# Prompt attention of a hybrid decoder layer: heads in pairs, one of either key group, each score product on one half of the array's rows

## The edit

The padded copies go: `KT` holds both groups' keys in their own 64 rows, `KCG` and the memsets go, and one copy replaces two. Each score product takes 64 rows, the lower or the upper half by group. The units of a branch come in the order of heads 0, 4, 1, 5, 2, 6, 3, 7. TensorE now issues two units at a time: both score products, both masks, both transposes (of the pair before), both value products (of the pair before that). VectorE's and ScalarE's loops are as they were.

```diff
--- before.py
+++ after.py
@@ -1270,8 +1270,7 @@
     bk, cb, ident, MIX = v['bk'], v['cb'], v['ident'], v['MIX']
     QT = sb(scope, "QT", [P, 2, R, SEQ])
 
-    KT = sb(scope, "KT", [P, G, 2, SEQ])
-    KCG = sb(scope, "KCG", [P, G, 32])
+    KT = sb(scope, "KT", [P, 2, SEQ])
     KC = sb(scope, "KCp", [P, 32])
     VC = sb(scope, "VCp", [P, 1, P])
     early = scope.enter_context(ExitStack())
@@ -1285,7 +1284,7 @@
         cp = Compress(v, 2, PG, RP, XT, HT, HS, KC, VC)
         pe = Steps(pe_s, ["T0", "T1", "H0", "C0", "H1", "C1"] + [f"{x}{t}" for t in range(4) for x in ("Tq", "Tr", "Tk")])
         act = Steps(act_s, ["X0", "X1", "HT0", "HS0", "HT1", "HS1"] + [f"Tr{t}" for t in range(4)])
-        dve = Steps(dve_s, ["z1", "z2", "z3", "R0", "R1", "A0", "C0", "k0", "k1", "A1", "C1"] + [f"{x}{t}" for t in range(4) for x in ("Tq", "Tk", "Tl")])
+        dve = Steps(dve_s, ["z1", "R0", "R1", "A0", "C0", "A1", "C1"] + [f"{x}{t}" for t in range(4) for x in ("Tq", "Tk")])
 
         @block.sync
         def _(e):
@@ -1314,7 +1313,7 @@
                     mm = nc.tensor.transpose(bk(1, 4)[:, r, :], QRP[:, t, 1, r * P:(r + 1) * P], ident)
                 pe.done(e, f"Tr{t}", mm)
                 if t:
-                    dve.wait(e, f"Tl{t-1}")
+                    dve.wait(e, f"Tk{t-1}")
                 for i in range(2):
                     mm = nc.tensor.transpose(bk(2, 4)[:, i, :], U[t][:, NKV + 256 * (i + 1):NKV + 256 * (i + 1) + P], ident)
                 pe.done(e, f"Tk{t}", mm)
@@ -1333,25 +1332,19 @@
 
         @block.vector
         def _(e):
-            dve.done(e, "z1", nc.vector.memset(HS[:, :, :], 0.0))
-            dve.done(e, "z2", nc.vector.memset(KCG[:, :, :], 0.0))
-            dve.link(e, "z3", nc.vector.memset(KT[:, :, :, :], 0.0))
+            dve.link(e, "z1", nc.vector.memset(HS[:, :, :], 0.0))
             e.wait_ge(rows, 48)
             for i in range(2):
                 cp.side_by_side(e, dve, pe, i, i)
             cp.join(e, dve, act, pe, 0)
             cp.keep(e, dve, pe, 0)
-            dve.wait(e, "C0")
-            for g in range(G):
-                dve.done(e, f"k{g}", nc.vector.tensor_copy(KCG[g * HD:(g + 1) * HD, g, :], KC[g * HD:(g + 1) * HD, :]))
             cp.join(e, dve, act, pe, 1)
             cp.keep(e, dve, pe, 1)
             for t in range(4):
                 pe.wait(e, f"Tq{t}")
                 dve.done(e, f"Tq{t}", nc.vector.tensor_copy(QT[:, 0, :, t * P:(t + 1) * P], bk(0, 4)))
                 pe.wait(e, f"Tk{t}")
-                for g in range(G):
-                    dve.done(e, f"T{'kl'[g]}{t}", nc.vector.tensor_copy(KT[g * HD:(g + 1) * HD, g, :, t * P:(t + 1) * P], bk(2, 4)[g * HD:(g + 1) * HD, 0:2, :]))
+                dve.done(e, f"Tk{t}", nc.vector.tensor_copy(KT[:, :, t * P:(t + 1) * P], bk(2, 4)[:, 0:2, :]))
 
     early.close()
     DEEP = 4
@@ -1363,7 +1356,7 @@
     fac = sb(scope, "fac", [P, NH])
     T1 = sb(scope, "T1", [P, 512])
     NO = sb(scope, "NO", [P, 512])
-    units = [(qt, br, h) for qt in range(4) for br in range(3) for h in range(NH)]
+    units = [(qt, br, h) for qt in range(4) for br in range(3) for h in (0, 4, 1, 5, 2, 6, 3, 7)]
     NU = len(units)
     with stage(["score", "shift", "exped", "turned", "copied_dve", "copied_act", "used", "link_s", "merged"]) as \
             (block, (score, shift, exped, turned, copied_dve, copied_act, used, link_s, merged)):
@@ -1386,14 +1379,19 @@
         @block.tensor
         def _(e):
             def scores(u):
-                qt, br, h = units[u]
-                g, r, n = h // R, h % R, keys(u)
-                if u >= DEEP:
-                    e.wait_ge(exped, u - DEEP + 1)
-                kt = KCG[:, g, 0:n] if br == 0 else KT[:, g, br - 1, 0:n]
-                nc.tensor.matmul(sbank(u)[:, 0:n], QT[:, min(br, 1), r, qt * P:(qt + 1) * P], kt, start=True, stop=False)
-                m = cb('cmask', 32)[:, qt, 0:n] if br == 0 else cb('causal')
-                nc.tensor.matmul(sbank(u)[:, 0 if br == 0 else qt * P:n], cb('identb'), m, start=False, stop=True).then_inc(score, 1)
+                for w in (u, u + 1):
+                    qt, br, h = units[w]
+                    g, r, n = h // R, h % R, keys(w)
+                    o = g * HD
+                    if w >= DEEP:
+                        e.wait_ge(exped, w - DEEP + 1)
+                    kt = KC[o:o + HD, 0:n] if br == 0 else KT[o:o + HD, br - 1, 0:n]
+                    nc.tensor.matmul(sbank(w)[:, 0:n], QT[o:o + HD, min(br, 1), r, qt * P:(qt + 1) * P], kt, start=True, stop=False)
+                for w in (u, u + 1):
+                    qt, br, h = units[w]
+                    n = keys(w)
+                    m = cb('cmask', 32)[:, qt, 0:n] if br == 0 else cb('causal')
+                    nc.tensor.matmul(sbank(w)[:, 0 if br == 0 else qt * P:n], cb('identb'), m, start=False, stop=True).then_inc(score, 1)
 
             def turn(u):
                 n = keys(u)
@@ -1409,7 +1407,7 @@
                 qt, br, h = units[u]
                 g, n, q = h // R, keys(u), u // NH
                 e.wait_ge(copied[u % 2], u // 2 + 1)
-                if h == 0 and q >= 2:
+                if u % NH == 0 and q >= 2:
                     e.wait_ge(merged, q - 1)
                 for j in range(-(-n // P)):
                     m = min(P, n - j * P)
@@ -1417,12 +1415,14 @@
                     mm = nc.tensor.matmul(bk(4 + q % 2)[:, h * HD:(h + 1) * HD], PT[0:m, u % 2, j, :], vv, start=(j == 0), stop=(j == -(-n // P) - 1))
                 mm.then_inc(used, 1)
 
-            for u in range(NU + 3):
+            for u in range(0, NU + 4, 2):
                 if u < NU:
                     scores(u)
                 if 2 <= u < NU + 2:
                     turn(u - 2)
-                if u >= 3:
+                    turn(u - 1)
+                if u >= 4:
+                    values(u - 4)
                     values(u - 3)
 
         @block.scalar
```

## What the kernel has to compute

```python
SEQ = 512; HEAD_DIM = 64; NSA_HEADS = 8; NSA_KV_HEADS = 2; NSA_GROUP = 4
def _nsa_compressed(q, qpos, k_c, v_c):
    qg = q.reshape(B, T, NSA_KV_HEADS, NSA_GROUP, D)
    s = jnp.einsum('btgrd,bngd->btgrn', qg, k_c).astype(jnp.float32) * (HEAD_DIM ** -0.5)
    end = jnp.arange(nc) * CMP_STRIDE + (CMP_BLOCK - 1)
    mask = (end[None, :] <= qpos[:, None])[None, :, None, None, :]
    p = _masked_softmax(s, mask)
    o = jnp.einsum('btgrn,bngd->btgrd', p.astype(v_c.dtype), v_c).reshape(B, T, H, D)
...
def _window_attend(q, qpos, k, v, kpos):
    qg = q.reshape(B, Tq, NSA_KV_HEADS, NSA_GROUP, D)
    s = jnp.einsum('btgrd,blgd->btgrl', qg, k).astype(jnp.float32) * (HEAD_DIM ** -0.5)
...
    no = gate[:, :, 0] * o_cmp + gate[:, :, 1] * o_sel + gate[:, :, 2] * o_win
    no = no.reshape(B, T, NSA_WIDTH) * jax.nn.silu(pr['nsa_g'].astype(jnp.float32))
```

## The kernel as it stood

| | before |
|---|---|
| measured, median of 3 | 2726.25 us (2725.95 to 2731.45) |
| profiled execution | 2735.34 us, span 2733.7 us |
| TensorE busy (matmuls) | 2246.8 us, 82% |
| TensorE weight loads | 1672.6 us, 61% |
| VectorE busy | 1320.9 us, 48% |
| ScalarE busy | 729.2 us, 27% |
| GpSimd busy | 302.7 us, 11% |
| mean granted TensorE clock | 0.840 |

### One profiled run, no edit

How to read it: one execution, slowest core, us unless ns; L and a number is a source line. 1 busy time by engine, 2 the same in 40 slices (tenths; PEclk the granted TensorE clock), 3 DMA queues, 4 the chain that set the end, 5 groups by cost and what they waited for, 6 DMA issues and landing times. The chain is left out here.

```text
span 2733.7 us, 35979 instructions
## 1 busy us (share of the span) xinstructions
PE 2246.8 (82%) x12280; PEld 1672.6 (61%) x12280; DVE 1320.9 (48%) x3088; ACT 729.2 (27%) x1512; POOL 302.7 (11%) x516
## 2 busy tenths in 40 slices
PE   6989657649967999997979896576499589999977
PEld 3544447637646888887345444576377468878863
DVE  1353476535535656564123434765355356566531
ACT  1120011114423444441212101111144234444302
POOL 0000000000032332320000000000000323324100
PEclk9999769756888999995979997697568889999859
DMA  4444010010055866662024430100100658768410
GB/s 145 149 143 119 10 34 1 2 47 1 1 131 141 182 160 148 147 134 62 21 102 145 146 116 10 34 1 2 47 1 1 136 132 183 168 143 187 107 70 35
DMA packets 176236, 242.05 MB, mean 89 GB/s; under 512 B 50406, under 2 KB 133126, under 8 KB 175372
## 3 DMA queue, kind: packets, MB, share of 16 engines
q1 hardware_dynamic: 151468, 172.51, 23.8%
q0 software_dynamic: 24576, 67.14, 10.5%
HBM read 223.17 MB, written 24.97 MB: 91 GB/s over the span
## 5 line engine op out<-in xcount | busy, mean ns | idle before, releaser
L588 PE MATMUL bank<-W,hT 128*128 128x512 f32 (+3 forms) x1152 | 447.8, 542 | 30.5 <-DMA W<-in_w_in 21.4
L1526 POOL DMA_DIRECT2D PC<-in_cache_nsa_kv x256 | 151.3, 591 | 2138.6 <-DVEq L195 1690.6
L588 PEld LDWEIGHTS bank<-W,hT 128*128 128x128 f32 x1152 | 218.6, 195 | 229.6 <-issue 183.1
L1212 PE MATMUL bank<-XT,W 128*128 128x256 f32 (+1 forms) x768 | 253.9, 466 | 0.0
L1194 PE MATMUL bank<-CF,RP 128*128 128x128 f32 x1024 | 152.4, 296 | 39.6 <-DVE RP L1182 37.7
L1201 ACT ACTIVATE XT<-bank 128x512 f32<-128x512 f32 x256 | 139.8, 593 | 165.7 <-PE bank L1194 165.7
L1212 PEld LDWEIGHTS bank<-XT,W 128*128 128x128 f32 x768 | 135.9, 191 | 50.9 <-issue 38.0
L1526 POOL DMA_DIRECT2D PS<-in_cache_nsa_kv x256 | 151.3, 591 | 141.2 <-issue 129.4
L1194 PEld LDWEIGHTS bank<-CF,RP 128*128 128x128 f32 x1024 | 123.6, 153 | 51.4 <-DVE RP L1182 40.9
L1730 PE MATMUL bank<-QBD,PS 128*128 128x64 f32 x1024 | 147.4, 294 | 0.0
L1730 PEld LDWEIGHTS bank<-QBD,PS 128*128 128x128 f32 x1024 | 146.2, 218 | 0.7
(11 more groups left out here) (378 smaller groups left out, 3709.6 us busy)
## 6 DMA issues: line engine op xcount, KB each, us to landing
PC<-in_cache_nsa_kv SPq DMA_DIRECT2D x256, 128.0 KB, 4.6
PC<-in_cache_nsa_kv POOLq DMA_DIRECT2D x256, 128.0 KB, 4.2
PS<-in_cache_nsa_kv POOLq DMA_DIRECT2D x256, 128.0 KB, 5.9
PS<-in_cache_nsa_kv SPq DMA_DIRECT2D x256, 128.0 KB, 6.3
W<-in_w_in SPq DMA_DIRECT2D x48, 512.0 KB, 4.5
XS<-scratch_conv_p SPq DMA_DIRECT2D x24, 384.0 KB
PW<-in_state_nsa_win SPq DMA_DIRECT2D x16, 512.0 KB, 3.8
Wo<-in_w_out SPq DMA_DIRECT2D x4, 2048.0 KB, 11.7
```

The lines of the kernel that those rows point to most:

```text
L588: return nc.tensor.matmul(bk((c * NTILE + t) % 8)[:, 0:b - a], hT[:, k, t * P:(t + 1) * P], W[:, k // 2, k % 2, 0:b - a], start=(k == 0), ...
L1212: mm = nc_(self.v).tensor.matmul(out, self.v['W1'][:, kv, s, :], seg[:, s], start=(s == 0), stop=(s == SEG // PAIRS - 1))
L1526: e.dma_start(where[side * HD:(side + 1) * HD, slot, :, :], A['cache_nsa_kv'][l, page].rearrange("(p r) a g d -> p r (a g d)", r=PAIRS)[:, ...
```

## On the chip

The edit cost 1.2% of the run time.

| | before | after |
|---|---|---|
| measured, median | 2726.1 us (2719.18 to 2731.45, 4 runs) | 2757.18 us (2750.85 to 2764.74, 4 runs) |
| ratio after/before | | 1.0117 (95% interval 1.0082 to 1.0151) |
| span of the profiled execution | 2733.7 us | 2753.8 us |
| attention stage, layer one | 161.8 us | 180.0 us |
| attention stage, layer two | 161.7 us | 178.4 us |

The kernel is 31 us slower by the medians. In the two traces both stages together are 34.9 us longer (18.2 + 16.7). The stage is taken from the first score product to the last value product; the ends are read from the trace. What sets that spread was not looked into; so the stages are compared, not the spans.

The account below looks back on a forecast made before the run. TensorE's instruction stream was taken to set the attention stage's end. Per layer 14 us (products) + 1.5 us (copies) - 4 us (net stall) = 11.5 us, 23 us over both layers: 2703 us, between 2677 and 2723.

Parts of the forecast that it names:

- passes on the two halves overlap: Score products in the attention stage: a lone pair of heads takes three pass times instead of four, a quarter less.
- 14 us of gain per layer, taken at the clock of before: Attention-stage score products, busy 78 us per layer: a quarter is 19 us, counted as 14 us because records overlap their neighbours.
- about 0.5 us of new stall per merge, 6 us per layer: TensorE waiting behind VectorE's merge between a pair's row maxima: about 0.5 us for each of twelve merges, 6 us per layer.
- 2 us per layer back, as transposes and values run in pairs: Attention stage: transposes and value products run in pairs, taking 2 us per layer off the 6 us of new stall.
- a saving of 1.5 us per layer ahead of the stage: Before the attention stage: two half copies of KT become one copy, four times, estimated at 1.5 us less.
- The strongest way to the other side: Attention stage: row-count changes and merge stalls cost 32 us per layer against 15.5 us gained, 2759 us; chance of slower 0.08.

## Looking back

### Why the prediction was wrong

The prediction was 2703 us, 23 us faster; the kernel took 2757.18 us against 2726.1 us, ratio 1.0117. Two steps failed. The stall behind a merge was mis-sized: 6 us per layer were forecast, and the waits grew by 14.0 and 16.0 us. And the 14 us gained by the 64-row products were taken at the granted clock of before, without a reason, while that clock fell.

**Main cause of the measured outcome.** The merge of a branch stands on VectorE between the row maxima of the two heads of a pair, and a merge can start only when the last values of its branch are done; from there TensorE has only the next pair's scores and the first head's transpose to do before it needs the second head's exponential. After each of the eleven merges of a stage that have a pair behind them it waits for that exponential, up to 3.1 us. TensorE's waits for the exponential grew from 7.4 to 21.4 us in layer one and from 7.4 to 23.4 us in layer two, 30.0 us together, of 34.9 us by which the two stages grew. With nothing changed but the merge moved behind both maxima, the waits were 7.1 and 9.7 us and the kernel took 2719.88 us, ratio to the kernel before 0.9949 (0.992 to 0.9978). With the merge between the maxima and the score products back on 128 rows, the kernel took 2761.41 us, ratio 1.0102 (1.0058 to 1.0146): the pair order with the merge between the maxima makes the whole slowdown without any 64-row product.

**Step: passes on the two halves overlap.** Right, and its size was put too low. The prediction said that a lone pair of heads, one on either half of the rows, takes three pass times instead of four. At full clock, with 512 keys, the pair order with 128-row products and then the kernel after show (timeline of TensorE):

```profile
756.86 1.94 PE L1396 MATMUL bank<-KT,QT 128*128 128x512 f32 x4
758.64 0.28 PE L1401 MATMUL bank<-CB 128*128 128x128 bf16 x2
758.75 1.04 PE L1410 MATMUL bank<-CF,Pr 128*128 128x128 f32 x8
759.63 1.90 PE L1422 MATMUL bank<-UP,PT 128*128 128x64 f32 x16
761.36 1.94 PE L1396 MATMUL bank<-KT,QT 128*128 128x512 f32 x4
```

```profile
755.61 1.13 PE L1389 MATMUL bank<-KT,QT 64*128 64x512 f32 x4
756.67 0.28 PE L1394 MATMUL bank<-CB 128*128 128x128 bf16 x2
756.79 1.09 PE L1403 MATMUL bank<-CF,Pr 128*128 128x128 f32 x8
757.72 1.90 PE L1415 MATMUL bank<-UP,PT 128*128 128x64 f32 x16
759.55 1.13 PE L1389 MATMUL bank<-KT,QT 64*128 64x512 f32 x4
```

Four passes hold the mask product back by 1.06 us instead of 1.78 us, so 0.72 us goes, 40% and not a quarter. The pair's period falls from 4.50 to 3.94 us; 0.16 us of the 0.72 us is lost again at the masks, transposes and values (0.93 instead of 0.88 us for the transposes and 1.83 instead of 1.73 us for the values, from start to start). The Trainium skill, in TensorE: Matmul & The Clock Gate, Part 3: Packing small matmuls, says that small products, each at a tile position of its own, can run concurrently in the same array; these two timelines agree, with 1.06 against 1.78 us.

**Step: 14 us of gain per layer, taken at the clock of before.** This is the step that failed on the gain side: the prediction counted a quarter of the products' time as won and put a change of the granted clock at nothing, without a reason. Busy time times granted clock is a rough measure of TensorE's work in the stage, in us at full clock:

| kernel | stage, layers one and two | busy | clock | busy x clock |
|---|---|---|---|---|
| before | 161.8, 161.7 us | 154.2, 154.1 us | 0.77, 0.77 | 119, 119 |
| pairs, 128 rows, merge between | 175.4, 175.5 us | 149.8, 149.8 us | 0.80, 0.80 | 120, 120 |
| pairs, 128 rows, merge late | 154.1, 159.5 us | 145.2, 149.1 us | 0.81, 0.79 | 118, 118 |
| pairs, 64 rows, merge between (after) | 180.0, 178.4 us | 158.4, 154.9 us | 0.65, 0.67 | 103, 104 |
| pairs, 64 rows, merge late | 157.2, 152.8 us | 149.4, 142.4 us | 0.70, 0.74 | 105, 105 |
| old order, 64 rows | 246.1, 246.1 us | 245.8, 245.8 us | 0.51, 0.51 | 125, 125 |

In pairs the 64-row products take 13 to 17 us of work at full clock out of a layer, more than was forecast: 14 us at the clock of before, 0.77, are 11 us at full clock. The granted clock takes them back: wherever the products have 64 rows it is lower, 0.65 and 0.67 against 0.80 with the same order and the same merge, 0.70 and 0.74 against 0.81 and 0.79 with the late merge. So these runs cannot tell the gain of the halves from nothing: 2719.88 us with 64 rows and 2716.92 us with 128 rows, both with the late merge, ratios 0.9949 (0.992 to 0.9978) and 0.9937 (0.9903 to 0.9972). That the 64-row products by themselves lower the clock was shown alone: in the old order, without waits (0.3 us), 64-row products held the stage at 0.51 and the kernel at 2890.26 us, ratio 1.0589. There the engine was busy by its records in all of the last 81.00 us and was granted 0.50. The Trainium skill, in TensorE: Matmul & The Clock Gate, Part 1: The HAM clock gate, says that the clock is set by how busy the engine has been recently. If busy is read as the profile's busy time, this measurement differs, since an engine without a gap in its records stayed at the lower level, and the measurement decides.

**Step: about 0.5 us of new stall per merge, 6 us per layer.** Right in kind, and this is the step that failed on the cost side, by its size. The new waits are 14.0 and 16.0 us per layer, over twelve merges 1.2 to 1.3 us each. The prediction set a chain of up to 3.5 us (merge, maximum, exponential) against 2 us of score work, which leaves up to 1.5 us, and booked 0.5 us without saying why. The chain is longest where the work beside it is shortest: after a merge of three full-width operations come the compressed keys, whose scores and masks for a pair took TensorE 0.41 us (733.16 to 733.57 us), so almost the whole chain showed, waits of 2.72, 2.72 and 3.09 us in layer one. But long score products did not hide it either: after a merge of two such operations the waits were 1.48 to 2.24 us, 2.16 us of it at 512 keys. By the medians the place of the merge was worth 37 us with 64-row products and 44 us with 128-row products, 19 and 22 us per layer.

**Step: 2 us per layer back, as transposes and values run in pairs.** Not shown apart. With 128-row products in pairs and the late merge the kernel took 2716.92 us against 2729.56 us before, 6 us less per layer, but its stages were also granted a higher clock (0.81 and 0.79 instead of 0.77), and their work at full clock was nearly the same (118 against 119 us).

**Step: a saving of 1.5 us per layer ahead of the stage.** Missed: nothing came of it in layer one and 0.7 us in layer two. From the first compression product to the first score product it is 21.0 us before (585.0 to 606.0) and 21.0 us after (582.7 to 603.7) in layer one, 20.9 and 20.2 us in layer two. The copies did get shorter, 0.42 instead of 0.88 us for each of the four, but VectorE then waited for TensorE's transposes, up to 0.59 us at a time. In layer one TensorE's second round of transposes also still ran at half clock (0.50 up to 600 us; four transposes took 1.06 us instead of 0.68 us before); in layer two, the clock rose at the same round in both traces.

**The strongest way to the other side** was named as 2759 us, from a merge stall of 1.5 us and 0.3 us per pair for emptying the array when the row count changes. The time came out there, but in part by luck. The stall is near what was measured (18 us per layer, the waits grew by 14.0 and 16.0 us). The other term, 14.4 us per layer, is not seen: from the masks of a pair to the next pair's scores, 64-row pairs took 0.16 us longer than 128-row pairs in the full-clock timelines above, and at half clock no longer (compressed keys, 1.67 and 1.67 us; 256 keys, 1.79 against 1.82 us). What stood in its place is the lower clock.

**What stays open.** Why the clock is lower with 64-row products was not tried; the padding before was zeros, and those stages were granted 0.77 to 0.81, so non-zero values in the added rows are not needed for it. Why the pair order on 128 rows is granted a little more (0.80) than the order before (0.77) is open too. That the waits lower the clock of 64-row kernels a little (0.65 and 0.67 with them, 0.70 and 0.74 with few) is read from one trace of each; the clock of the whole kernel points the same way (0.823 to 0.831 in 4 runs, 0.831 to 0.842 in 10), but no run separates the waits from the rest of the timing.

### What to carry to other kernels

When an engine is made to issue in groups, look at what the other engines do between the members of a group: rare work that used to have the scores, transposes and values of several units beside it (here a merge of 1.3 to 2.8 us) now has little more than one pair's scores, and it shows most at the shortest units. Work out what a TensorE change saves at full clock, and then ask what clock it will be granted: in this stage, which before ran at 0.77 on average and so between the two levels, half-height products lost in clock all that they won in overlap. Moving the rare work behind the whole group changed three lines and was worth 37 us by the medians on 64 rows and 44 us on 128 rows.

### What the runs showed of the hardware that was not expected

- With the score products on 64 of 128 rows, in the old order, TensorE stayed at 1.2 GHz (0.50) for 211 us without a gap in its records; with the same products padded with zeros to 128 rows the stage ran at a mean of 0.77.
- 25.4 us of waits in pieces of up to 3.1 us did not lower the clock of 128-row work: 0.80, against 0.81 and 0.79 with 8.4 and 9.9 us of waits.
- Two f32 products of 512 columns on the two halves took 1.06 us up to the next product's start, against 1.78 us on the full rows: 60%, with only one pair side by side.
- At half clock a lone 64-row product is a little dearer than a 128-row one: with 31 keys the mask product starts 0.56 us behind it (700.37 to 700.93 us) instead of 0.45 us (720.31 to 720.76 us). The mask's weight load starts together with its product instead of 0.21 us ahead of it; that this is the reason is argued, not shown. The rows, of the 64-row product in the old order and then of the kernel before:

```profile
700.37 0.63 PE L1388 MATMUL bank<-KCp,QT 64*128 64x31 f32 x2
700.93 0.10 PEld L1390 LDWEIGHTS bank<-CB 128*128 128x128 bf16 x1
700.93 0.21 PE L1390 MATMUL bank<-CB 128*128 128x31 bf16 x1
```

```profile
720.31 0.64 PE L1394 MATMUL bank<-KCG,QT 128*128 128x31 f32 x2
720.55 0.29 PEld L1396 LDWEIGHTS bank<-CB 128*128 128x128 bf16 x1
720.76 0.21 PE L1396 MATMUL bank<-CB 128*128 128x31 bf16 x1
```
